# Normed inputs for the later blocks of four input stages, with PSUM read by ScalarE alone

## What was changed

From each stage's thirteenth item on (`PLAIN_AT = 12`), TensorE takes a plainly normed input of 256 columns, high part X_HI and low part X_LO, in place of the raised one. It is made chunk by chunk at the items 3 to 11: VectorE forms x times column scale times root (H), ScalarE adds the shift into X_HI, and one item later VectorE forms X_LO. TensorE waits for all eight chunks ahead of the thirteenth item. The plain blocks are no longer scaled by VectorE; ScalarE reads them from PSUM. The final norm of the block before moves from the items 5 to 12 to the items 14 to 21; the squares of the feed-forward stage are held back during the items 3 to 11 and done two at a time later; the mixed input of `out3` lies in U_HI and U_LO, and the queries and keys of the second block have other places. `in2`, `ff1` and `in3` call the new helpers alike; one of each kind is shown.

```diff
+PLAIN_AT = 12
+NORM_AT = 3
+FIRST_AT = 14
...
+def plain(units, it):
+
+    return it["b"] - units[0]["items"][0]["b"] >= PLAIN_AT
...
-        QA2 = ar(2 * K1, 4, T)
-        KA2 = ar(3 * K1, 4, T)
+        QA2 = ar(22 * K1, 4, T)
+        KA2 = ar(18 * K1, 4, T)
...
-                return dense_blocks(units, lambda it: (U_HI, U_LO), raise_input(), ready="u_split", each=each)
+                whole = split_input() + KD
+
+                def src(it):
+                    if not plain(units, it):
+                        return U_HI, U_LO
+                    pe.wait_ge(S("x_split"), whole)
+                    return X_HI, X_LO
+
+                return dense_blocks(units, src, raise_input(), ready="u_split", each=each)
...
-                dense(out3[l], OUT3_ORDER)
+                dense(out3[l], OUT3_ORDER, (U_HI[:, :, 0:T], U_LO[:, :, 0:T]))
...
+            def evacuate_row(units, it, dst, func=ACT.Identity, scale=1.0):
+
+                if plain(units, it):
+                    evacuate(it, dst, func, scale)
+                else:
+                    evacuate_scaled(it, dst, func, scale)
+
+            normed = [0]
+
+            def plain_high(i, shift):
+
+                if NORM_AT <= i < NORM_AT + KD:
+                    c = i - NORM_AT
+                    normed[0] += 1
+                    act.wait_ge(S("u_normed"), normed[0])
+                    mark(act.activation(X_HI[:, c, :], H[:, c, :], ACT.Identity, bias=shift[:, c:c + 1]), "plain_high")
...
+                            evacuate_row(in3[l], it, QA3[:, n, :], scale=0.125)
...
+                        plain_high(i, mod[:, 4 + l, 0:8])
...
-            def split(x, c, k=1):
-
-                link(dve.tensor_copy(X_HI[:, c:c + k, :], x[:, c:c + k, :]))
-                low(x, X_HI, X_LO, c, k)
+            def split(x, c, k=1, hi=X_HI, lo=X_LO):
+
+                link(dve.tensor_copy(hi[:, c:c + k, 0:T], x[:, c:c + k, :]))
+                low(x, hi[:, :, 0:T], lo[:, :, 0:T], c, k)
...
+            normed = [0]
+
+            def plain_input(i, s_col, shift):
+
+                c = i - NORM_AT
+                if 0 <= c < KD:
+                    mark(stt(H[:, c, :], X[:, c, :], col(s_col, c), R[:, 0:T], ALU.mult, ALU.mult), "u_normed")
+                if 1 <= c <= KD:
+                    normed[0] += 1
+                    waits("plain_high", normed[0])
+                    mark(stt(X_LO[:, c - 1, :], H[:, c - 1, :], shift[:, c - 1:c], X_HI[:, c - 1, :].bitcast(F32),
+                             ALU.add, ALU.subtract), "x_split")
...
-                if i == 4:
+                if i == FIRST_AT - 1:
                     first_norms[0] += 1
                     waits("rooted_first", first_norms[0])
                     link(dve.reciprocal(R_FIRST, R_FIRST))
-                if 5 <= i < 5 + KD:
-                    c = i - 5
+                if FIRST_AT <= i < FIRST_AT + KD:
+                    c = i - FIRST_AT
...
-                            scale_rows(it)
+                            if not plain(units, it):
+                                scale_rows(it)
                             low_parts(it["s"] + HI)
+                        plain_input(i, s_col, shift)
...
-            previous = None
-            for g in ff1:
-                for it in g["items"]:
+            squared = 0
+            blocks = [it for g in ff1 for it in g["items"]]
+            for i, it in enumerate(blocks):
+                if not plain(ff1, it):
                     scale_rows(it)
-                    low_parts(it["s"] + HI)
-                    if previous is not None:
-                        square_out(previous)
-                    previous = it
-            square_out(previous)
+                low_parts(it["s"] + HI)
+                plain_input(i, S_FF1, mod[:, 3, 0:8])
+                if not NORM_AT <= i <= NORM_AT + KD:
+                    for _ in range(2):
+                        if squared < i:
+                            square_out(blocks[squared])
+                            squared += 1
+            for it in blocks[squared:]:
+                square_out(it)
...
-                        split(CAT3, c - 1)
+                        split(CAT3, c - 1, hi=U_HI, lo=U_LO)
```

More of the change, by code:

```diff
@@ L682, in dense_blocks, with dense @@
                         yield
-            def dense(units, order=range(KD)):
-                for _ in dense_blocks(units, lambda it: (X_HI, X_LO), split_input(), order=order):
+            def dense(units, order=range(KD), x=(X_HI, X_LO)):
+                for _ in dense_blocks(units, lambda it: x, split_input(), order=order):
                     pass
@@ L1302, in in2_out @@
             def in2_out():
-                for it in [it for g in in2 for it in g["items"]]:
+                for i, it in enumerate([it for g in in2 for it in g["items"]]):
                     n = it.get("n")
@@ L1307, in in2_out @@
                     elif n < 4:
-                        evacuate_scaled(it, QA2[:, n, :], scale=0.125)
+                        evacuate_row(in2, it, QA2[:, n, :], scale=0.125)
                     elif n < 8:
-                        evacuate_scaled(it, KA2[:, n - 4, :])
+                        evacuate_row(in2, it, KA2[:, n - 4, :])
                     elif n < 12:
-                        evacuate_scaled(it, VF[:, n - 8, :])
+                        evacuate_row(in2, it, VF[:, n - 8, :])
                     elif n < 16:
-                        evacuate_scaled(it, UA[:, n - 12, :], ACT.Gelu_apprx_tanh)
+                        evacuate_row(in2, it, UA[:, n - 12, :], ACT.Gelu_apprx_tanh)
                     elif n < 20:
-                        evacuate_scaled(it, VF[:, n - 16, :], ACT.Gelu_apprx_tanh)
+                        evacuate_row(in2, it, VF[:, n - 16, :], ACT.Gelu_apprx_tanh)
                     elif n < 28:
-                        evacuate_scaled(it, GA[:, n - 20, :], ACT.Sigmoid)
+                        evacuate_row(in2, it, GA[:, n - 20, :], ACT.Sigmoid)
                     else:
-                        evacuate_scaled(it, GB[:, n - 28, :], ACT.Sigmoid)
+                        evacuate_row(in2, it, GB[:, n - 28, :], ACT.Sigmoid)
+                    plain_high(i, mod[:, 2, 0:8])
                     yield
@@ L1387, in _ @@
             roots(False, ff1)
-            for g in ff1:
-                for it in g["items"]:
-                    evacuate_scaled(it, HFF[:, it["n"], :], ACT.Relu)
-                    act.wait_ge(S("evacuated"), it["b"] + 1)
-                    mark(act.activation(FF_HI[:, it["n"], :], HFF[:, it["n"], :], ACT.Square), "ff_high")
+            for i, it in enumerate([it for g in ff1 for it in g["items"]]):
+                evacuate_row(ff1, it, HFF[:, it["n"], :], ACT.Relu)
+                act.wait_ge(S("evacuated"), it["b"] + 1)
+                mark(act.activation(FF_HI[:, it["n"], :], HFF[:, it["n"], :], ACT.Square), "ff_high")
+                plain_high(i, mod[:, 3, 0:8])
             for g in ff2:
@@ L1410, in in3_out @@
                 def in3_out():
-                    for it in [it for g in in3[l] for it in g["items"]]:
+                    for i, it in enumerate([it for g in in3[l] for it in g["items"]]):
                         n = it.get("n")
@@ L1415, in in3_out @@
                         elif n < 4:
-                            evacuate_scaled(it, QA3[:, n, :], scale=0.125)
+                            evacuate_row(in3[l], it, QA3[:, n, :], scale=0.125)
                         elif n < 8:
-                            evacuate_scaled(it, KA3[:, n - 4, :])
+                            evacuate_row(in3[l], it, KA3[:, n - 4, :])
                         elif n < 12:
-                            evacuate_scaled(it, VF[:, n - 8, :])
+                            evacuate_row(in3[l], it, VF[:, n - 8, :])
                         else:
                             q = (n - 12) // 4
-                            evacuate_scaled(it, (HQ, CU, CB, CC, CS)[q][:, n % 4, :],
+                            evacuate_row(in3[l], it, (HQ, CU, CB, CC, CS)[q][:, n % 4, :],
                                             ACT.Silu if q in (0, 4) else ACT.Identity)
+                        plain_high(i, mod[:, 4 + l, 0:8])
                         yield
@@ L1863, in _, with softmax @@
             heads = [0]
-            def softmax(units, bias, ao_out, between=lambda h: None, gain=None):
+            def softmax(units, bias, ao_out, s_col, shift, between=lambda h: None, gain=None):
                 items = iter(enumerate([it for g in units for it in g["items"]]))
@@ L1929, in _ @@
             softmax(in2, lambda h: C("causal"), lambda c: dve.tensor_copy(AO[:, c, :], ps[:, 7, 0:T]),
-                    gating_values, "g_final")
+                    S_IN2, mod[:, 2, 0:8], gating_values, "g_final")
             waits("sgu", 1)
@@ L2029, in att_out @@
                     if c > 0:
-                        split(CAT3, c - 1)
+                        split(CAT3, c - 1, hi=U_HI, lo=U_LO)
```

(10 more changed lines are left out.)

## The computation

```python
# second block
h = rmsnorm(x, g_mix[l]) * (1 + scale1) + shift1
proj = h @ w_in[l]                       # 1024 -> 4608, then attention and gating
h = rmsnorm(x, g_ffn[l]) * (1 + scale2) + shift2
x = x + gate2 * (jnp.square(jax.nn.relu(h @ w_ff1[l])) @ w_ff2[l])     # 1024 -> 4096 -> 1024
# third block, two layers
h = rms_norm_3(x, pre_norm_g[l]) * (1.0 + scale[:, None, :]) + shift[:, None, :]
proj = h @ w_in[l]                       # 1024 -> 4096, then attention and a short convolution
mix = jnp.concatenate([att, cnv], axis=-1) @ w_out[l]
x = x + gate[:, None, :] * rms_norm_3(mix, post_norm_g[l])
```

## The kernel as it stood

| | us |
|---|---|
| median of three executions | 2343.17 (2339.92 to 2350.2) |
| the profiled execution's own time | 2345.14 |
| its span | 2342.9 |
| PE busy in the span | 1818.3 (78%) |
| VectorE (DVE) busy | 733.9 (31%) |
| ScalarE (ACT) busy | 543.6 (23%) |
| rows scaled on VectorE (L1622), x96 from 1850 us on | 40.4 |

### One profiled run, no edit

The page is one execution under the profiler, slowest core; times in us unless marked ns, Lnnn a source line. Parts: engine busy times, 40 slices in busy tenths (PEclk is TensorE's granted clock), DMA queues, the critical chain, the costliest instruction groups (busy, mean ns, idle before and its releaser), DMA issues.

```text
span 2342.9 us, 33320 instructions
## 1 busy us (share of the span) xinstructions
PE 1818.3 (78%) x14666; PEld 1111.6 (47%) x14666; DVE 733.9 (31%) x1170; ACT 543.6 (23%) x858; POOL 54.3 (2%) x70
## 2 busy tenths in 40 slices
PE   5999887667667667766766676667699999999897
PEld 3897663211221122122112212211488899998896
DVE  4325640000000000000000000001475686578777
ACT  3430131000000000000000000000376465465573
POOL 0005000000000000000000000000000000000000
PEclk7998988655775665567567656665899999999998
DMA  9856499999999999999999999999843455654441
GB/s 365 277 199 265 181 371 388 425 425 425 425 426 426 425 425 426 426 425 425 426 425 426 425 425 425 426 425 426 320 162 127 154 180 189 199 181 143 153 136 64
DMA packets 153202, 760.59 MB, mean 325 GB/s; under 512 B 9719, under 2 KB 96503, under 8 KB 99480
## 3 DMA queue, kind: packets, MB, share of 16 engines
q1 hardware_dynamic: 149448, 754.07, 80.4%
q10 hardware_dynamic: 3664, 5.24, 0.9%
HBM read 756.13 MB, written 3.14 MB: 324 GB/s over the span
## 4 chain that ended last, share of the span: by engine, by line
DMA 51%; PE 36%; DVE 7%; ACT 3%; issue 1%; SPq 0%; DVEq 0%; ACTq 0%
DMA ring<-in_w_exp_down 18%; DMA ring<-in_w_exp_up 16%; DMA ring<-in_w_exp_gate 15%; PE ps L677 14%; PE ps L933 4%; PE ps L1069 4%; PE ps L628 3%; PE ps L595 2%; DVE ring_lo L1465 2%; PE ps L819 1%; PE ps L947 1%; PE ps L1051 1%; DMA ring<-in_w_ada 1%; ACT w_hi L1110 1%; PE ps L671 1%
## 5 line engine op out<-in xcount | busy, mean ns | idle before, releaser
L933 PE MATMUL ps<-ring,arena 128*32 128x352 f32 x2048 | 323.6, 781 | 104.0 <-DMA ring<-in_w_exp_up 55.0
L1465 DVE TENSOR_TENSOR ring_lo<-ring,w_hi 128x1024 fp32r<-128x1024 f32 x220 | 267.7, 1221 | 142.7 <-ACT w_hi L1110 141.7
L677 PE MATMUL ps<-u_hi,w_hi 128*128 128x258 f32 x960 | 275.5, 287 | 1.3 <-DVE ring_lo L1465 1.1
L933 PE MATMUL ps<-arena 128*32 128x352 f32 x1536 | 209.1, 684 | 85.1 <-DMA arena<-in_w_exp_gate 44.8
L677 PE MATMUL ps<-u_hi,ring_lo 128*128 128x258 f32 x960 | 271.2, 282 | 0.0
L677 PE MATMUL ps<-u_lo,w_hi 128*128 128x258 f32 x960 | 271.0, 282 | 0.0
L1110 ACT ACTIVATE w_hi<-ring 128x1024 fp32r<-128x1024 f32 x220 | 230.6, 1052 | 104.5 <-DMA ring<-in_w_in 48.8
L1810 DVE TENSOR_TENSOR arena<-arena,ps 128x704 f32<-128x704 f32 x15 | 13.3, 888 | 758.3 <-PE ps L933 758.3
L933 PEld LDWEIGHTS ps<-ring,arena 128*32 128x32 f32 x2048 | 75.1, 156 | 349.9 <-DMA ring<-in_w_exp_up 130.7
L947 PE MATMUL ps<-ring,arena 128*32 128x256 f32 x1536 | 122.2, 462 | 122.1 <-DMA ring<-in_w_exp_down 122.1
L1282 ACT ACTIVATE arena<-ps 128x256 f32<-128x256 f32 x16 | 6.1, 384 | 809.6 <-PE ps L947 809.6
(11 more groups left out here) (267 smaller groups left out, 2295.2 us busy)
## 6 DMA issues: line engine op xcount, KB each, us to landing
ring<-in_w_exp_down SPq DMA_DIRECT2D x64, 1536.0 KB, 26.2
ring<-in_w_exp_gate SPq DMA_DIRECT2D x64, 1408.0 KB, 23.5
ring<-in_w_exp_up SPq DMA_DIRECT2D x64, 1408.0 KB, 24.4
ring<-in_w_ada SPq DMA_DIRECT2D x48, 1536.0 KB, 9.2
arena<-in_w_exp_gate SPq DMA_DIRECT2D x48, 1408.0 KB, 23.3
arena<-in_w_exp_up SPq DMA_DIRECT2D x48, 1408.0 KB, 25.1
ring<-in_w_in SPq DMA_DIRECT2D x38, 1536.0 KB, 7.1
arena<-in_w_exp_down SPq DMA_DIRECT2D x32, 1536.0 KB, 24.8
```

The source lines that it names most:

```text
L677: m = pe.matmul(ps[:, bank, 0:a.shape[-1]], w, a, start=(k == 0 and j == 0), stop=(k == KD - 1 and j == 2))
L933: m = pe.matmul(ps[32 * j:32 * j + 32, 2 * (k // 8) + i, 0:FJ // 2], XCUR[:, k % 8, :], SLOT[s][:, at:at + FJ // 2], start=(k % 8 == 0), s ...
L1465: tt(slot(c["u"], KD, c["w"], of=ring_lo)[:, :, at], slot(c["u"], KD, c["w"])[:, :, at], w_hi[:, s % HI, :, :].bitcast(F32), ALU.subtract) ...
```

## Measured

The edit cost 1.4% of the run time.

The changed kernel takes 2378.18 us (median of four, 2375.78 to 2381.36) against 2346.68 us of the kernel before (median of four): a ratio of 1.0142, with a 95% interval of 1.0118 to 1.0167. It is slower, by 31.5 us. Its profiled execution took 2376.0 us, with a span of 2373.9.

What follows compares the result with a forecast made beforehand. TensorE was taken as the limit almost throughout the four stages. Stalls of 25 us less 11 gained (4 from plain blocks, 7 from relief) gave 14 us slower, shaded to 11: 2354 us, range 2337 to 2369.

Steps and rivals of the forecast that it cites:

- the barrier: Ahead of block 12 in four stages, TensorE waits for all eight plain chunks: three stalls of 7 us, one of 4.
- The place alone: Last low part at item 11, behind block 11's end: at least 2.8 us; 6 us behind the first softmax in attention stages.
- the term for the round: New operation, high copy, next weight's high and low parts take about 3.3 us a block, over 2.88: VectorE 1 to 3 us later.
- one place only: Added delay counted only as TensorE's stalls ahead of block 12 in the four stages, 25 us in all.
- the relief: VectorE, freed of 20 to 24 scalings a stage against 16 new operations, lets TensorE win back 7 us idle time in all.
- the 4 us that this was to give: On TensorE, about 84 plain blocks at 2.83 us in place of raised ones at 2.88 save 4 us.

## Afterwards

### Why the prediction was wrong

**The main cause.** The change makes VectorE and ScalarE late in the four stages, and the kernel took 2378.18 us against 2346.68. Most of it is TensorE standing ahead of the thirteenth item of each stage for the last chunk of the plain input: 9.97, 6.77, 9.89 and 9.80 us, 36.4 in all. Two things make that chunk so late. One is its place, behind the end of a block, a weight's two parts and, in the attention stages, the first softmax. The other is the order of the operations on VectorE and ScalarE, in which each waits for the other once an item: a round of the two takes 3.15 us where TensorE takes 2.88 for a block, so the backlog that they carry from the stage's beginning is never worked off. With this round broken (ScalarE's high part of a chunk one item behind VectorE's first operation) and the place kept, 19.5 us of the stalls were left and the kernel took 2359.91 us: at this place the round adds 16.9 of the 36.4 us. With both mended (chunks begun three items earlier too), and every operation of the change kept, the kernel took 2343.03 us (median of ten) against 2343.73 before, a ratio of 0.9994 (0.9976 to 1.0012). By the medians the whole loss of 31.5 us thus hangs on where the operations stand, given the plain blocks behind them.

That an engine does nothing else while the head of its order waits is what the trace shows: ScalarE idle for 1.29 us ahead of each chunk's high part in the attention stages, with the next weight's high copy standing behind it. The Trainium skill says so of both engines, in "TensorE: Matmul & The Clock Gate", section "Architectural detail: the array is 16× 32×32, not 1× 128×128": ScalarE and VectorE are strict first-in first-out; the trace agrees, by those 1.29 us.

**Right: the barrier.** The prediction said that TensorE would stand ahead of block 12, four times, behind operations that wait for block 11's end. It does, and this wait is the largest of the changed kernel's matmuls.

**Wrong: its size, the step that failed.** The prediction forecast 2354 us, 11 over the time of before that was known then, with three stalls of 7 us and one of 4, 25 in all; measured are 36.4. Its sum had two parts. The place alone was to cost about 6 us in an attention stage and 2.8 in the feed-forward stage, and that was nearly right: with the round broken the stalls were 5.65, 2.52, 5.65 and 5.65 us. The step that failed is the term for the round. Its length was priced well (about 3.3 us, measured 3.15), but it was to make VectorE only "1 to 3 us later still", of which about 1 us went into each stall; measured are 4.15 to 4.32 us a stall (9.97, 6.77, 9.89 and 9.80 less those four). In the third block's first layer VectorE begins the first softmax 18.96 us after the reciprocal root ends in the kernel before and 23.61 us after it in the changed kernel: 4.65 us later. Before, VectorE caught up with TensorE ahead of that softmax and waited for it, 0.92 us an item at the end; with a round of 3.15 us it never does.

**Wrong: one place only.** The prediction saw the delay as a matter of the barrier alone, the wait ahead of the thirteenth item. With the chunks made and never used, so that nothing waits for one, the kernel still took 2372.16 us, 28.4 over before: weights' low parts held TensorE for 12.0 us instead of 2.2, and the turned probabilities for 11.2 instead of 6.0. With the plain input used from four items later on, so that nothing waits at the barrier, it took 2362.96 us.

**Missing: the clock and the second product.** The sum had no term for what follows a stall. Behind the four barriers the first 48 matmuls took 7.26, 7.20, 7.45 and 7.51 us instead of 5.66, 1.5 to 1.9 us more each, with the granted clock near 0.5 (1.2 GHz) for about their first 3 us. And the second feed-forward product, which the change doesn't touch, took 90.33 us instead of 86.95. Without any barrier the clock had its part as well: with the chunks made and never used, TensorE's busy time from the second block's first reciprocal root on grew by 14.1 us, about as much as its idle time (15.4), at a mean granted clock of 0.96 instead of 0.98.

**Right in number, in part by luck: the relief.** 7 us of idle time was to come back from a VectorE with less to scale. From the second block's first reciprocal root to the last layer's out product, TensorE's idle time went from 30.1 us to 59.5, 29.4 more; with 36.4 of new stalls, 7.0 came back elsewhere. About 2.2 us of these seem to be no relief: the waits for the turned probabilities behind the first softmaxes (1.15, 1.14 and 0.17 us) shrank to 0.24 us in all right behind stalls of 10 us, in which the other engines went on, and were 2.96, 2.83 and 1.99 us where the plain input began four items later and that stall was gone. A plain block did take 2.83 us instead of 2.88, but the 4 us that this was to give are not seen: TensorE's busy time over those stretches rose by 8.2 us, from 582.6 to 590.8, and the slow clock and the second product lie in it. The two stretches differ by 37.6 us, more than the 31.5 by the medians: the profiled execution of the changed kernel came to its second block 7 us sooner.

**Open.** With the chunks made, the round broken and no chunk used, the kernel still took 2366.5 us (1.0092, 1.0057 to 1.0128). So the added work, or its late place, which that kernel keeps, has a price of its own. With the plain blocks used, the same order took 2359.91 us in spite of 19.5 us at the barriers, so the plain blocks seem to pay some of it back; that is argued from the two times and not shown. How the price divides between the chunks, the moved final norm and the squares done later was not tried. Nor is it settled how much of the time the round and the chunks' late place each cost: mending the round alone gave back 18 us, the place alone 20, both together 35.

### What to carry to other kernels

Before an operation is put into a gap of an engine's fixed order, follow the ring that it closes: if A's new operation waits for B inside an item, and B's next needs what A does behind it, the item takes the sum of the round, and the engines' busy shares don't show it (here VectorE stood idle for 0.79 us and ScalarE for 1.29 of a round of 3.15). Taking the handed-over piece one item later breaks such a ring without an operation more; here that alone gave back 18 us. And between the last piece of something and a barrier that wants it there should be as many items as the engines are late. The lateness is the backlog at the stage's beginning as well as the length of the operations, and whether it is worked off is seen in the trace: an engine that has caught up waits for TensorE.

### What the runs showed of the hardware that was not expected

The second feed-forward product, the same 768 matmuls of 256 columns at a granted clock of 1.00, took 86.95 us in the kernel before and 86.94 in both kernels whose blocks all stay raised, but 90.33 or 90.34 in all five kernels with plain blocks: 113 against 118 ns a matmul, from the first to the last. The plain blocks (2.83 us for 24 matmuls of 256 columns) run at 118 ns too. What sets the two rates was not found.

Waits much shorter than the barriers cost clock too, and not always. With the plain input from the seventeenth item on, a wait of 2.52 us for the second block's turned probabilities was followed by windows of 2 us at 0.78, 0.50 and 0.86 of the clock; with the chunks made and never used, a wait of 2.60 us at the same place was followed by some 3 us at 0.50; in the kernel before, a wait of 2.61 us there left it at 1.00. What made the difference was not found.
